# Second attention's head in one program, late modulation moved, and the experts' opening reordered

### What does this kernel compute?

```python
mod = silu(c) @ w_ada + b_ada                      # six vectors of 1024
h = rms_norm(x, g_pre_mix) * (1.0 + sc1) + sh1
proj = h @ w_in
y_mla = mla_attention(...)                         # 8 heads, causal
y_dsa = dsa_attention(...)                         # 8 heads, 2 key heads, best 128 keys of an index, bias by distance
mix = concatenate([y_mla, y_dsa]) @ w_o
x = x + gt1 * rms_norm(mix, g_post_mix)
h2 = rms_norm(x, g_pre_ffn) * (1.0 + sc2) + sh2
ffn = moe_ffn(h2, ...)                             # 32 experts, 4 for each token
x = x + gt2 * rms_norm(ffn, g_post_ffn)
```

### What does the change do?

The head of the second attention becomes one block: TensorE turns the queries and then the doubled keys, ScalarE takes all six results, VectorE doubles keys and makes distances, SyncE loads the positions; `turn_stage` goes. Zeros are written in two stages (11 in the middle stage, 21 in the first attention). Of the modulation's jobs, 26 instead of 20 fall to the second attention, from its unit 12 on, and 9 to the closing. In the experts' opening, four copies on VectorE replace four transfers of an identity; three pieces are split ahead of the bias; the turn of the first expert's activations moves into the next expert's first product, behind eight pieces. The signatures that carry `aside`, the counts of events and the body of `turn_stage` are left out.

```diff
--- before.py
+++ after.py
@@ -68,7 +68,8 @@
 RAW = 6
 PARTS = 7
 ADA_PARTS, MIX_PARTS = 5, 5
-LATE_FIRST, LATE_SECOND = 20, 15
+LATE_FIRST, LATE_SECOND = 26, 9
+ZEROS_FIRST = 11
 COPY_FROM, FIRST_SPLIT = 7, 3
 
 
@@ -583,50 +584,11 @@
                         exps(u)
                     if u >= 2:
                         copy(u - 2)
-                    if late is not None and u >= 6 and u % 4 != 3:
-                        late.scale(act, min(1, LATE_FIRST - late.scaling))
+                    if late is not None and u >= 12:
+                        late.scale(act, min(2 if u in (18, 22, 26, 30) else 1, LATE_FIRST - late.scaling))
     for s in (scores, biased, probs, turned, turned_sb, summed, done):
         s.passed(n)
     close(chains)
-
-
-def turn_stage(core, turns):
-
-
...
 def opening_stage(core, pieces, x, diag, xT, cols, silu_c, posi, late, turned_by, W):
...
@@ -963,6 +925,7 @@
             @block.sync
             def _(sp):
                 pieces.load_ahead(sp, 0)
+                aside(sp, range(ZEROS_FIRST))
 
             @block.tensor
             def _(pe):
@@ -1114,14 +1077,14 @@
         qT = hT[0:QK1]
         kT = core.sb("mla_kT", [QK1, H1, S], ctx=ctx)
         v = core.sb("mla_v", [P, T, H1 * VDIM], ctx=ctx)
-        middle_stage(core, pieces, proj, sel, latent, qT, kT, v, cos, sin)
+        middle_stage(core, pieces, proj, sel, latent, qT, kT, v, cos, sin, aside)
         units = []
         for t in range(T):
             keys = (t + 1) * P
             for h in range(H1):
                 units.append((qT[:, h, t * P:(t + 1) * P], kT[:, h, 0:keys], core.mask[:, (T - 1 - t) * P:(T - 1 - t) * P + keys],
                               lambda j, h=h: v[:, j, h * VDIM:(h + 1) * VDIM], y[:, t, h * VDIM:(h + 1) * VDIM], keys))
-        attention_stage(core, units, QK1 ** -0.5, prepare, aside=lambda sp: aside(sp, range(E - LATE_SECOND // 3 - LATE_FIRST // 3)))
+        attention_stage(core, units, QK1 ** -0.5, prepare, aside=lambda sp: aside(sp, range(ZEROS_FIRST, E)))
 
 
 def selection(core, sel, best):
@@ -1146,7 +1109,7 @@
     return some
 
 
-def dsa_stages(core, proj, y, hT, posf, W, sel, aside, late):
+def dsa_stages(core, proj, y, hT, posf, W, sel, late):
 
     nc = core.nc
     qo, ko, vo = OFF1[3:6]
@@ -1157,18 +1120,40 @@
         twice = core.sb("dsa_twice", [P, T, 2, P], ctx=ctx)
         posk_i = core.sb("key_pos_i", [P, S], I32, ctx=ctx)
         biasb = core.sb("dsa_bias", [P, 2, S], ctx=ctx)
-        chains, positions_full = [], core.event("key_positions_full")
+        chains, positions_full, turned, twice_ready = [], core.event("key_positions_full"), core.event("turned"), core.event("twice_ready")
         with nc.Block() as block:
+            @block.sync
+            def _(sp):
+                sp.dma_start(posk_i[:], W["positions"][0].partition_broadcast(P)).then_inc(positions_full.sem, 16)
+
+            @block.tensor
+            def _(pe):
+                for c in range(4):
+                    for t in range(T):
+                        last = nc.tensor.transpose(core.psum[:, c, t * P:(t + 1) * P], proj[:, t, qo + c * P:qo + (c + 1) * P], core.ident[:])
+                    last.then_inc(turned.sem, 1)
+                pe.wait_ge(*twice_ready(1))
+                for g in range(KV2):
+                    for t in range(T):
+                        last = nc.tensor.transpose(core.psum[:, 4 + g, t * P:(t + 1) * P], twice[:, t, g, :], core.ident[:])
+                    last.then_inc(turned.sem, 1)
+
             @block.scalar
             def _(act):
-                act.dma_start(posk_i[:], W["positions"][0].partition_broadcast(P)).then_inc(positions_full.sem, 16)
+                for c in range(4):
+                    act.wait_ge(*turned(c + 1))
+                    nc.scalar.activation(qT[:, c, :], core.psum[:, c, :], ACT.Copy)
+                for g in range(KV2):
+                    act.wait_ge(*turned(5 + g))
+                    nc.scalar.activation(kT[:, g, :], core.psum[:, 4 + g, :], ACT.Copy)
 
             @block.vector
             def _(dve):
                 step = core.step("dve_step", dve, chains)
                 for g in range(2):
                     nc.vector.tensor_copy(twice[:, :, 0, g * HD:(g + 1) * HD], proj[:, :, ko:ko + HD])
-                    nc.vector.tensor_copy(twice[:, :, 1, g * HD:(g + 1) * HD], proj[:, :, ko + HD:ko + 2 * HD])
+                    last = nc.vector.tensor_copy(twice[:, :, 1, g * HD:(g + 1) * HD], proj[:, :, ko + HD:ko + 2 * HD])
+                last.then_inc(twice_ready.sem, 1)
 
                 dve.wait_ge(*positions_full(16))
                 step(nc.vector.tensor_copy(biasb[:, 0, :], posk_i[:]))
@@ -1176,10 +1161,7 @@
                     step(nc.vector.tensor_scalar(dist[:, t, :], biasb[:, 0, :], posf[:, t:t + 1], None, ALU.subtract))
                     nc.vector.scalar_tensor_tensor(out=dist[:, t, :], in0=dist[:, t, :], scalar=-1.0, in1=dist[:, t, :], op0=ALU.mult, op1=ALU.max)
         close(chains)
-        positions_full.passed(16)
-        turns = [(kT[:, g, :], [twice[:, t, g, :] for t in range(T)], core.ident) for g in range(KV2)]
-        turns += [(qT[:, c, :], [proj[:, t, qo + c * P:qo + (c + 1) * P] for t in range(T)], core.ident) for c in range(4)]
-        turn_stage(core, turns)
+        positions_full.passed(16); turned.passed(4 + KV2); twice_ready.passed(1)
         units = []
         for t in range(T):
             keys = (t + 1) * P
@@ -1197,11 +1179,7 @@
 
         
         def transfers(sp):
-            first = E - LATE_SECOND // 3 - LATE_FIRST // 3
-            for i in range(LATE_FIRST):
-                late.load(sp, 1)
-                if i % 3 == 2:
-                    aside(sp, range(first + i // 3, first + i // 3 + 1))
+            late.load(sp, LATE_FIRST)
 
         attention_stage(core, units, HD ** -0.5, alibi, aside=transfers, late=late)
 
...
@@ -1427,10 +1405,7 @@
                 sp.dma_start(before, W["before"]).then_inc(consts_in.sem, 16)
                 sp.dma_start(iota, W["iota"][:, 0:P]).then_inc(consts_in.sem, 16)
                 sp.dma_start(tok, W["tok"]).then_inc(consts_in.sem, 16)
-                for i in range(LATE_SECOND):
-                    late.load(sp, 1)
-                    if i % 3 == 2:
-                        aside(sp, range(E - LATE_SECOND // 3 + i // 3, E - LATE_SECOND // 3 + i // 3 + 1))
+                late.load(sp, LATE_SECOND)
                 sp.wait_ge(*pieces.low(first + 2 * PIECES))
                 for k in range(pieces.places):
                     moe.load(sp, moe.first_piece(0, k), moe.first_src(W, 0, k))
@@ -1579,7 +1554,7 @@
                         act.wait_ge(*turned(j + 1))
                         nc.scalar.activation(chunk(hT[0], j), part(j), ACT.Copy).then_inc(copied.sem, 1)
                     pieces.split_high(act, first + t + 1)
-                late.scale(act, 6)
+                late.scale(act, 5)
                 for t in range(T - 1):
                     first_half(t)
                 for q in range(1, PIECES):
@@ -1590,12 +1565,10 @@
                 sum_copy(1, 6)
                 of_y(0)
                 sum_copy(2, 4)
-                late.scale(act, 2)
+                late.scale(act, LATE_SECOND)
                 of_y(1)
-                late.scale(act, 2)
                 of_x(0)
                 of_y(2)
-                late.scale(act, LATE_SECOND)
                 of_x(1)
                 of_y(3)
                 copies(0)
@@ -1772,7 +1745,6 @@
                 for g in range(4):
                     rows = slice(g * E, (g + 1) * E)
                     sp.dma_start(b1_raw[rows], W["b_mlp1"][0].rearrange("e (i two n) -> e i two n", two=2, n=BANK)[:, :, g // 2, :]).then_inc(b1_full.sem, 16)
-                    sp.dma_start(four[rows], W["ident"][0:E, 0:E]).then_inc(b1_full.sem, 16)
                 for k in range(E_RAW, W1_PIECES):
                     moe.load(sp, moe.first_piece(0, k), moe.first_src(W, 0, k))
                 with sp.Fori(1, E) as e:
@@ -1813,7 +1785,7 @@
                         last = nc.tensor.transpose(banks[:, 4 + k // 4, (k % 4) * P:(k % 4 + 1) * P], xg[:, q, k * P:(k + 1) * P], core.ident[:])
                     last.then_inc(x_turned.sem, 1)
 
-                def hidden(e, first):
+                def hidden(e, first, middle=None):
                     pe.wait_ge(*expert_chosen(e + 1))
                     if not first:
                         pe.wait_ge(*glu_taken(e))
@@ -1823,6 +1795,8 @@
                         nc.tensor.matmul(banks[:, n, :], chosen[rows], b1[rows, n // 2, :], start=True, stop=False)
                     pe.wait_ge(*xT_low(e + 1))
                     for k in range(W1_PIECES):
+                        if k == E_PARTS and middle is not None:
+                            middle()
                         piece = moe.first_piece(e, k)
                         pe.wait_ge(*moe.low(moe.through(piece)))
                         for n in range(2):
```

(25 more changed lines are left out.)

### What did one profiled run look like?

One profiled execution on the slowest core, in us unless ns is written; L12 is line 12 of the kernel. 1 busy time (PEld: TensorE's weight loads), 2 busy tenths in 40 slices (PEclk: granted clock), 3 DMA queues, 4 the chain that ended last, 5 costly groups with the idle time before them and its releaser, 6 DMA issues. The chain is left out here.

```text
span 3069.6 us, 40916 instructions
## 1 busy us (share of the span) xinstructions
PE 2885.9 (94%) x13474; PEld 2285.9 (74%) x13474; DVE 2160.5 (70%) x3016; ACT 1630.7 (53%) x2149; POOL 161.7 (5%) x120
## 2 busy tenths in 40 slices
PE   7987987899999999999997799999999998999998
PEld 6745666788888888888885576688887766688887
DVE  5477666899999999999996666554454466554444
ACT  5233553888888888888884425432232335343222
POOL 0000550000000000000002100000000000000000
PEclk9956586999999999999998899999999999999999
DMA  6167675899999999999997321233232320223322
GB/s 238 55 214 250 232 264 183 332 385 380 387 389 388 388 382 381 389 389 389 390 377 272 126 69 32 78 99 102 76 110 91 108 69 28 96 89 103 98 85 85
DMA packets 292110, 660.07 MB, mean 215 GB/s; under 512 B 21306, under 2 KB 145994, under 8 KB 291988
## 3 DMA queue, kind: packets, MB, share of 16 engines
q1 hardware_dynamic: 276178, 603.54, 53.2%
q0 software_dynamic: 10272, 37.04, 3.2%
q10 hardware_dynamic: 5538, 17.87, 1.5%
HBM read 582.86 MB, written 75.50 MB: 214 GB/s over the span
## 5 line engine op out<-in xcount | busy, mean ns | idle before, releaser
L1358 DVE TENSOR_TENSOR weights_low<-pieces,weights_high 128x1024 fp32r<-128x1024 f32 x768 | 890.2, 1219 | 71.7 <-ACT weights_high L1351 62.6
L1351 ACT ACTIVATE weights_high<-pieces 128x1024 fp32r<-128x1024 f32 x768 | 804.5, 1061 | 201.1 <-PE banks L261 201.0
L259 PE MATMUL banks<-weights_high,xT_high 128*128 128x512 f32 x1024 | 402.8, 393 | 1.3 <-DVE weights_low L1358 1.3
L260 PE MATMUL banks<-weights_low,xT_high 128*128 128x512 f32 x1024 | 399.2, 390 | 0.0
L261 PE MATMUL banks<-weights_high,xT_low 128*128 128x512 f32 x1024 | 399.0, 390 | 0.0
L2218 ACT ACTIVATE weights_high<-pieces 128x1024 fp32r<-128x1024 f32 x192 | 200.8, 1053 | 322.7 <-DMA pieces<-in_w_up 249.8
L2222 DVE TENSOR_TENSOR weights_low<-pieces,weights_high 128x1024 fp32r<-128x1024 f32 x192 | 233.6, 1223 | 117.2 <-ACT weights_high L2218 116.3
L259 PE MATMUL banks<-hT_high,weights_high 128*128 128x512 f32 x704 | 281.9, 400 | 2.8 <-DVE hT_low L3244 2.8
L260 PE MATMUL banks<-hT_low,weights_high 128*128 128x512 f32 x704 | 274.7, 390 | 0.0
L261 PE MATMUL banks<-hT_high,weights_low 128*128 128x512 f32 x704 | 274.4, 390 | 0.0
L259 PEld LDWEIGHTS banks<-weights_high,xT_high 128*128 128x128 f32 x1024 | 192.7, 188 | 52.8 <-issue 13.5
(11 more groups left out here) (459 smaller groups left out, 4647.1 us busy)
## 6 DMA issues: line engine op xcount, KB each, us to landing
pieces<-in_w_mlp SPq DMA_DIRECT2D x768, 512.0 KB, 7.5
expert_out<-mask SPq DMA_DIRECT2D x32, 1536.0 KB, 14.7
pieces<-in_w_up SPq DMA_DIRECT2D x64, 512.0 KB, 3.9
pieces<-in_w_down SPq DMA_DIRECT2D x64, 512.0 KB, 3.3
pieces<-in_w_in SPq DMA_DIRECT2D x56, 512.0 KB, 4.9
pieces<-in_w_ada SPq DMA_DIRECT2D x48, 512.0 KB, 5.9
expert_out<-y ACTq DMA_DIRECT2D x32, 512.0 KB, 7.6
pieces<-in_w_out SPq DMA_DIRECT2D x16, 512.0 KB, 4.7
```

The source lines that it names most:

```text
L259: nc.tensor.matmul(out, a[0], b[0], start=start, stop=False)
L260: nc.tensor.matmul(out, a[0], b[1], start=False, stop=False)
L1351: self.core.nc.scalar.activation(self.hi[:, c % E_PARTS, :], self.raw[:, c % E_RAW, :], ACT.Copy).then_inc(self.high.sem, 1)
L1358: self.core.nc.vector.tensor_tensor(self.lo[:, c % E_PARTS, :], self.raw[:, c % E_RAW, :], self.hi[:, c % E_PARTS, :], ALU.subtract).then_ ...
```

### What were the times without the change?

| what | value |
|---|---|
| three runs | 3076.72, 3066.01, 3076.51 us |
| profiled execution | 3071.43 us, span 3069.6 us |
| TensorE busy (matmul) | 2885.9 us, 94% |
| VectorE busy | 2160.5 us, 70% |
| ScalarE busy | 1630.7 us, 53% |
| GpSimd busy | 161.7 us, 5% |
| mean granted clock of TensorE | 0.936 of full |

### What was expected?

TensorE was taken to wait in two short stretches and be busy nearly throughout the experts behind them. The gains 6 + 3.5 + 1.5 - 1 = 10 us, with 0 for the turn, gave 3066.5 us, range 3056 to 3076.

### Did it help?

New time over old: 0.9955, so close to no change.

The changed kernel takes 3056.55 us (median of 13 executions) against 3070.85 us for the kernel before (13 executions on the same chip). The ratio is 0.9955, 95% interval 0.9945 to 0.9965. By this ratio it is 13.8 us less, between 10.7 and 16.9; the medians differ by 14.3. The profiled execution took 3055.08 us, span 3053.2 us. Executions of thousands of microseconds more (4720.35 us here, 5634.64 and 7126.23 us in the second experiment) are left out of the comparisons as disturbed; what disturbed them is not known.

What follows compares the result with a forecast made beforehand.

Steps and rivals of the forecast that it cites:

- The closing loses work worth about 1.5 us: Closing: scaling and sums moved into the attention, and zero writes, leave this stage, saving about 1.5 us.
- The head saves 6 us: Second attention's head: turns run under VectorE's distances, so the attention begins near 292.7 instead of 298.87, 6 us sooner.
- The experts' opening saves 3.5 us: Experts' opening: four transfers instead of eight land some 2.5 us earlier, three pieces split before the last; 3.5 us saved.
- Turning the first expert's activations later gives 0, within 2 us: Experts' opening: the late turn uses idle time, but TensorE waits before the ninth piece instead; 0, give or take 2.
- The last GpSimd sum adds 1 us to the attention: End of the second attention: the last GpSimd sum now follows the last unit, costing about 1 us.
- The way to a slower kernel: sums packed into the later units hold ScalarE and VectorE in the attention for 20 us: Second attention: some 1 us lost in each of twenty units, giving 3086 us; slower by over 0.5% had chance 0.05.

Runs made afterwards that it cites:

- the second experiment: The changed kernel with the modulation's jobs put back, 20 beside the second attention and 15 in the closing; two undisturbed executions, 3058.08 and 3063.99 us.

### Why was the prediction nearly right in size and wrong about the source?

The main cause of the measured gain is in the closing: GpSimd's last sums for the modulation no longer run beside VectorE's norm chain, on which the closing waits. In the kernel before five VectorE operations of that chain were held by them, the sum `x + mix` of 128 x 1024 to 3.31 us instead of 1.23 and one of a single column to 2.33 instead of 0.16; together 9.27 us. With the sums shortened to 16 columns and all else as before, the closing fell from 103.90 to 93.04 us and the kernel to 0.9970; with nothing but the modulation's jobs moved into the attention it fell to 92.88 us and the kernel to 0.9969, 9.5 of the 13.8 us.

The forecast was 3066.5 us, 10 us less, in a range of 3056 to 3076. Measured were 3056.55 us, at the range's lower end, and 13.8 us less, a change within 0.5%. Its reference had moved too, from 3076.51 us in three runs to 3070.85 in thirteen. Step by step:

- *The closing loses work worth about 1.5 us.* This step failed: 10.8 us. It priced the jobs and the zero writes that leave the closing, and took VectorE's durations as given. The rows to read are VectorE's own in the norm chain: one operation with one shape at 1.23 and at 3.31 us, the long ones each beside a GpSimd sum. The wait hides inside the operation's duration, so no wait or idle time shows it. The ends fit a wait for the sums: the single column began at 439.26 and ended at 441.59, and the two sums beside it ended at 441.58. For the long operation GpSimd began at 443.01, a sum alone takes 2.36 us, so 445.37; 1.23 us more for VectorE gives 446.60, and the operation ended at 446.81. A copy out of a bank at 428.59 took 0.68 us, its usual time, in the middle of a pair of sums (424.31 to 430.92). The Trainium skill, "SBUF — State Buffer", section "Who interferes with whom", says that a VectorE instruction with two SBUF inputs contends with a GpSimd instruction that reads SBUF, and calls the port pair they share an exclusive lock. The trace agrees: 3.31 against 1.23 us with two inputs in SBUF, no stretch for the copy from a bank. No run tests the port itself. And one input alone does not keep an operation clear here: a `tensor_scalar` of 128 x 4 with a single SBUF input took 0.89 us beside a sum, and 0.17 with the sums shortened; what held it no run shows.

- *The head saves 6 us.* Its length fell by 6.5 us, from 14.94 to 8.43, by the overlap foreseen: the distances are now the longer arm, and the turns lie under them. What shows of it in the kernel's time is less, though loosely measured: the new head alone gave 3.1 us (0 to 6.1), and putting the old one back into the changed kernel cost 1.4. Traces with the new head have a second attention of 97.8 to 98.15 us, the others, apart from the single trace of before, 97.15 to 97.66. This goes with the granted clock: with the old head the attention's first 2.0 to 2.9 us are granted 2.4 GHz, with the new one about 0.5 us or nothing, as the raised clock falls into the head itself. No run set the clock alone, and where the rest of the saving goes was not settled.

- *The experts' opening saves 3.5 us.* 2.3 us between the two traces, 37.14 against 39.40; against the other traces with the old opening (40.23 to 40.86) it is 3.1 to 3.7. VectorE reaches the bias after 7.4 us of the stage instead of 9.5, and the first product of weights begins after 12.7 instead of 16.0.

- *Turning the first expert's activations later gives 0, within 2 us.* The mechanism was right, the turn only moves TensorE's wait: 9.28 us in one became 5.87 and 3.51 us. The second wait comes with a fall of the granted clock to 1.2 GHz (the first product behind it takes 0.79 us, 0.39 at 2.4 GHz), so the sum is a loss: 38.78 us from the first to the second sigmoid, and 37.04 with the turn put back. That is 1.7 us, inside the 2 us allowed for.

- *The last GpSimd sum adds 1 us to the attention.* It did not: the sum ended at 387.10, VectorE at 387.50, and the attention took 97.15 us with 26 jobs and 97.18 with 20.

- *The way to a slower kernel: sums packed into the later units hold ScalarE and VectorE in the attention for 20 us.* VectorE was held there: its bias for each of the last eight units grew from 0.68 to 1.25 us. But for eight earlier units it fell from 1.42 to 0.59 us, so that the biases wider than 128 columns took 26 us in either kernel. And TensorE at 1.2 GHz begins the last units 4.65 us apart with or without the sums; the attention did not grow.

So the total came near for a poor reason: a gain seven times the size foreseen in the closing, made up for a head of whose saving only part shows in the time, an opening that gave somewhat less, and a turn that lost. The tail on GpSimd, feared to cost 1 us, cost nothing.

### What carries over to other kernels?

Before moving work to or from GpSimd, list the durations of one VectorE shape across the stage: here a second, longer value beside GpSimd's instructions was a wait that no idle time showed. Put GpSimd's elementwise sums where another engine sets the pace (here TensorE in the attention, where 0.57 us more on each of eight operations cost nothing), and keep them out of chains in which VectorE and ScalarE alternate. Moving a wait from the front of a long product into its middle saves nothing by itself, and here it cost 1.7 us.

### What was not expected of the hardware?

One trace of the kernel before granted TensorE 2.4 GHz from 390 us on, inside the attention's last units, and seven others, with the same units, 1.2 GHz until the closing had begun. That shortened the attention by 2.2 to 3.2 us (94.96 against 97.15 to 98.15) with no part of the change behind it. Comparing two single traces would have put this down to the change; it took the stage table of several kernels to see that it was not.
